# Loading the first two weight blocks of a hybrid decoder block in column halves

### Which function is being tuned?

```python
u = _rmsnorm(h, norm_mix_g[l])
z = jnp.einsum('bsd,dn->bsn', u, w_in[l])
q, k, v, pz, ga, gp = jnp.split(z, offs, axis=-1)
a = _attention_branch(q, k, v).astype(dt)          # dilations 1, 4, 16; 4 heads each
p = _pool_branch(pz, w_pool_grp[l], pool_scale[l]).astype(dt)
merged = (jax.nn.sigmoid(ga) * jnp.einsum('bsc,cd->bsd', a, w_att_out[l])
          + jax.nn.sigmoid(gp) * jnp.einsum('bsc,cd->bsd', p, w_pool_out[l]))
h = h + jnp.einsum('bsd,de->bse', merged, w_out[l])
m = _rmsnorm(h, norm_mlp_g[l])
hid = jnp.square(jax.nn.relu(jnp.einsum('bsd,df->bsf', m, w_mlp_in[l])))
h = h + jnp.einsum('bsf,fd->bsd', hid, w_mlp_out[l])
```

### Which lines change?

The two blocks k2 and q2 are laid out on the host with the first 128 columns of all eight row blocks ahead of the other 128. Each comes in two transfers of 256 KB, in the order k2 first half, q2 first half, k2 second half, q2 second half. The first halves have semaphores of their own, and a chain on columns 0 to 127 waits for that one alone. GpSimd asks for them when the second input tile is in (`x_in[1]`) and not the third (`x_in[2]`).

```diff
+HALVED = ("k2", "q2")
...
+        w_half = {name: ring(W_ORDER.index(name), "p (c k n) -> p c k n", c=2, k=8) for name in HALVED}
...
+        w_half_v = w_in.rearrange("(b p) (c k n) -> p b c k n", p=128, c=2, k=8)
...
+        half_in = {name: sem("half_in_" + name) for name in HALVED}
...
-                        loaded(pe, W_OF[kind](key))
+                        if W_OF[kind](key) in HALVED and key[2] == 0:
+                            pe.wait_ge(half_in[W_OF[kind](key)], 16)
+                        else:
+                            loaded(pe, W_OF[kind](key))
...
-                        w = w_at[W_OF[kind](key)]
+                        name = W_OF[kind](key)
+                        w = w_half[name][:, c, kc, :] if name in HALVED else w_at[name][:, kc, c * 128:(c + 1) * 128]
...
-            pool.wait_ge(x_in[2], 16)
-            weights(0)
-            weights(1)
+            pool.wait_ge(x_in[1], 16)
+            for c, ready in ((0, half_in), (1, w_of_slot)):
+                for i in range(2):
+                    name = W_ORDER[i]
+                    pool.dma_start(out=w_half[name][:, c], in_=w_half_v[:, W_IN.index(name), c]).then_inc(ready[name], 16)
```

More of the change, by code:

```diff
@@ L321, in ring @@
             return V(32 + 4 * (i % NSLOT), 4 * KB, BF16, pat, **kw)
-        w_at = {name: ring(i, k=2 if name[:2] == "po" else 8) for i, name in enumerate(W_ORDER)}
+        w_at = {name: ring(i, k=2 if name[:2] == "po" else 8) for i, name in enumerate(W_ORDER) if name not in HALVED}
+        w_half = {name: ring(W_ORDER.index(name), "p (c k n) -> p c k n", c=2, k=8) for name in HALVED}
         uTh = V(112, 32 * KB, BF16, "p (k t) -> p k t", k=8)
@@ L477, in chain @@
                             moving = uT[:, kc, T * 512:(T + 1) * 512]
-                        inst = pe.matmul(ps[:, 0:n], lhsT=w[:, kc, c * 128:(c + 1) * 128], rhs=moving, start=kc == 0, stop=kc == 7)
+                        inst = pe.matmul(ps[:, 0:n], lhsT=w, rhs=moving, start=kc == 0, stop=kc == 7)
                     elif kind == "v":
@@ L1122, in zero_rows @@
                     pool.memset(Qz[gi][rows, h, :].bitcast(F32), 0.0).then_inc(zero_set, 1)
+            w_of_slot = {name: w_ready[W_ORDER.index(name)] for name in HALVED}
             pool.dma_start(out=ident_b, in_=ident_d).then_inc(ident_in, 16)
-            pool.wait_ge(x_in[2], 16)
-            weights(0)
-            weights(1)
+            pool.wait_ge(x_in[1], 16)
[3 more added lines that the diff above has]
+                    pool.dma_start(out=w_half[name][:, c], in_=w_half_v[:, W_IN.index(name), c]).then_inc(ready[name], 16)
             zero_rows(2)
@@ L1253, in blocks_of, with block_of_w_in @@
         return np.ascontiguousarray(np.concatenate([p.reshape(k, 128, -1).transpose(1, 0, 2).reshape(128, -1) for p in parts(np.asarray(w, f)[0])]))
+    def block_of_w_in(w, name):
+        p = w[:, w_in_col(name):w_in_col(name) + 256]
+        if name not in HALVED:
+            return p
+        return p.reshape(8, 128, 2, 128).transpose(1, 2, 0, 3).reshape(128, 8, 256).transpose(1, 0, 2).reshape(1024, 256)
     common = {
-        "w_in": blocks_of(w_in, 8, lambda w: [w[:, w_in_col(name):w_in_col(name) + 256] for name in W_IN]),
+        "w_in": blocks_of(w_in, 8, lambda w: [block_of_w_in(w, name) for name in W_IN]),
         "w_att": np.ascontiguousarray(np.asarray(w_att_out, f)[0]),
```

### Where does the old version spend its time?

The page is one execution under the profiler, slowest core; times in us unless marked ns, Lnnn a source line. Parts: engine busy times, 40 slices in busy tenths (PEclk is TensorE's granted clock), DMA queues, the critical chain, the costliest instruction groups (busy, mean ns, idle before and its releaser), DMA issues.

```text
span 987.1 us, 16334 instructions; the slowest of 8 cores (985.8 to 987.1 us)
## 1 busy us (share of the span) xinstructions
PE 950.3 (96%) x5402; PEld 504.5 (51%) x5402; DVE 595.0 (60%) x821; ACT 356.7 (36%) x628; POOL 48.8 (5%) x67
## 2 busy tenths in 40 slices
PE   2899999999999999999999999999999999999997
PEld 1457877476776544444444444444444444444443
DVE  4795155687786443344577338475665838475577
ACT  4785177545776322222233330211112030202443
POOL 2211110102001000000000000000000000000000
PEclk9999999999999999999999999999999999999999
DMA  8973321304231950101394810504022050500034
GB/s 229 320 221 65 51 58 23 66 17 35 45 59 27 205 155 1 22 12 33 81 246 79 139 33 1 86 1 78 9 41 45 2 85 1 86 1 1 22 151 170
DMA packets 37679, 74.02 MB, mean 75 GB/s; under 512 B 21984, under 2 KB 21984, under 8 KB 35552
## 3 DMA queue, kind: packets, MB, share of 16 engines
q0 software_dynamic: 10368, 32.08, 20.4%
q1 hardware_dynamic: 27232, 40.90, 13.5%
HBM read 92.47 MB, written 8.39 MB: 102 GB/s over the span
## 4 chain that ended last, share of the span: by engine, by line
PE 91%; ACT 3%; DMA 2%; issue 2%; DVE 2%; SPq 0%; ACTq 0%; DVEq 0%; POOLq 0%
PE psf L434 67%; PE psf L478 8%; PE psf L482 6%; PE psf L489 3%; PE psf L512 1%; DMA arena<-w_in 1%; PE psf L560 1%; DMA arena<-xh 1%; PE psf L626 1%; ACT arena L757 1%; PE psf L554 1%; PE psf L574 1%; PE psf L592 1%; PE psf L609 1%; PE psf L503 1%
## 5 line engine op out<-in xcount | busy, mean ns | idle before, releaser
L434 PE MATMUL psf<-arena 128*128 128x512 bf16 x3072 | 663.7, 379 | 0.0
L434 PEld LDWEIGHTS psf<-arena 128*128 128x128 bf16 x3072 | 300.4, 98 | 361.5
L878 ACT ACTIVATE arena<-psf 128x512 f32<-128x512 f32 x128 | 76.4, 597 | 309.1 <-PE psf L434 309.1
L1068 DVE SCALAR_TENSOR_TENSOR arena<-psf,arena 128x512 f32<-128x512 f32 x224 | 166.9, 750 | 30.3 <-PE psf L434 11.4
L1056 DVE SCALAR_TENSOR_TENSOR arena<-psf,arena 128x512 bf16<-128x512 f32 x128 | 88.5, 692 | 135.4 <-ACT arena L878 135.4
L478 PE MATMUL psf<-arena 128*128 128x512 bf16 (+1 forms) x480 | 113.8, 378 | 4.0 <-DMA arena<-w_in 3.3
L1026 DVE TENSOR_TENSOR arena<-psf,arena 128x512 f32<-128x512 f32 x64 | 44.3, 692 | 96.6 <-PE psf L434 96.6
L863 ACT ACTIVATE arena<-psf 128x512 f32<-128x512 f32 x64 | 38.1, 597 | 118.4 <-PE psf L434 118.4
L834 ACT ACTIVATE arena<-arena 128x512 bf16<-128x512 f32 (+1 forms) x98 | 59.8, 618 | 29.5 <-DVE arena L988 18.9
L478 PEld LDWEIGHTS psf<-arena 128*128 128x128 bf16 x480 | 45.3, 99 | 47.9 <-issue 6.6
L482 PE MATMUL psf<-arena 128*128 128x256 bf16 x552 | 65.9, 273 | 0.0
(11 more groups left out here) (69 smaller groups left out, 473.9 us busy)
## 6 DMA issues: line engine op xcount, KB each, us to landing
arena<-xh SPq DMA_DIRECT2D x48, 512.0 KB, 12.1
arena<-w_m POOLq DMA_DIRECT2D x16, 1024.0 KB, 13.2
arena<-w_in POOLq DMA_DIRECT2D x20, 512.0 KB, 9.7
y<-arena SPq DMA_DIRECT2D x16, 512.0 KB, 2.6
arena<-w_out POOLq DMA_DIRECT2D x1, 2048.0 KB, 19.2
arena<-btab SPq DMA_DIRECT2D x3, 512.0 KB, 3.5
arena<-w_po POOLq DMA_DIRECT2D x4, 384.0 KB, 5.7
arena<-gmix_b SPq DMA_DIRECT2D x1, 512.0 KB, 8.7
```

The costliest lines, as they stand in the source:

```text
L434: inst = pe.matmul(o, lhsT=l, rhs=r, start=i == 0, stop=i == len(pairs) - 1)
L878: act.activation(out=rtmp[no % 2], in_=w512(ps), func=AF.Relu).then_inc(relu_done, 1)
L1068: dve.scalar_tensor_tensor(out=hbuf[s][:, hs], in0=w512(full(dve, key)), scalar=r2[:, s:s + 1], in1=hbuf[s][:, hs], op0=ALU.mult, op1=ALU. ...
```

### What were the times without the change?

| | before |
|---|---|
| median of 3 runs | 989.75 us (989.36 to 1013.11) |
| the profiled execution's own time | 988.74 us |
| its span, slowest core | 987.1 us |
| PE busy | 950.3 us, 96% |
| DVE busy | 595.0 us, 60% |
| ACT busy | 356.7 us, 36% |
| granted TensorE clock, all cores | 0.998 to 0.999 |

### What did the forecast say?

With TensorE busy for 96% of the span, only the opening could gain, at most 2.5 us; the fourth tile's delay left about 1.1 us, of which 1 us was carried to 988.8 us, 8 in 10 between 986.9 and 990.4.

### Did it help?

The kernel needs nearly the same time, 0.25% more.

| | before | changed |
|---|---|---|
| median | 989.36 us (989.12 to 1026.55, 13 runs) | 992.5 us (991.18 to 1170.19, 13 runs) |
| profiled execution's own time | 988.74 us | 991.45 us |
| span, slowest core | 987.1 us | 989.8 us |

The ratio is 1.0025, with a 95% interval of 1.0017 to 1.0034: 0.25% slower. It is within 2% but clear of the noise, and on the other side of the forecast. The wide upper ends of the ranges are executions in which a whole die ran at a lower clock; the ratio leaves those out.

What follows compares the result with a forecast made beforehand.

Steps and rivals of the forecast that it cites:

- The ceiling of the gain: First projection chain on TensorE: without any weight wait it starts at 20.6 instead of 23.09 us, at most 2.5 us gained.
- The delay of the fourth tile: Input tiles in the opening: fourth tile 1 to 1.5 us late, first chain starting near 22 us, gain about 1.1 us.
- which tiles share the engines with the weights: Transfer engines in the opening: the moved 1 MB is in flight together with the gains and the third and fourth tiles.
- I carry 1 us to the end: Behind the first chain: part of the 1.1 us gain may become ScalarE's wait for input tiles; 1 us stays.
- priced waits one for one: Steps up to the first chain: each microsecond that the fourth tile is late moves the chain by one.
- The way to the other side: Opening: third and fourth tiles 3.5 us late, chain starts near 24 us, time 991 us; chance of a slower verdict 0.01.

### Why was the prediction wrong?

The prediction was 988.8 us, 1 us faster, between 986.9 and 990.4 us; the kernel took 992.5 us, 0.25% slower than before.

**The main cause.** The request for the first two weight blocks came 3.7 us earlier, so their 1 MB shared the transfer engines with the fifth to eighth input tiles; before, the fifth and sixth were ahead of it. ScalarE squared the eighth tile at 27.9 us instead of 24.9 (medians of eight cores). TensorE then waited 1.9 to 4.5 us for the seventh turned tile instead of 0.75 to 1.2, and on four cores its granted clock fell behind that wait, which cost 1.7 us on each. On a fifth core the clock rose later than before. These five cores are 1.8 to 3.4 us longer; the other three had late tiles and kept the clock, and their spans are as before. With the column halves kept but asked for as late as before, the kernel took 988.1 us, 0.1% faster than before (interval 0.9979 to 1.0). With the whole blocks asked for early it took 990.9 us, 0.16% slower. With TensorE kept at work in the wait by twelve spare matmuls it took 989.4 us, the time of the kernel before, although the tiles were still late.

**The ceiling of the gain: right.** The prediction had the first projection chain on TensorE free to start at 20.6 us without any weight wait, against 23.09 us. It started at 21.0 us (median), and the weights were not what it waited for.

**The delay of the fourth tile: a little too large.** I took 1 to 1.5 us and a start near 22 us. The fourth tile's square moved by about 1 us (14.4 against 13.4 us, medians), and the chain gained 1.9 us, not 1.1.

**The first step that failed: which tiles share the engines with the weights.** I had the moved 1 MB in flight together with the third and fourth tiles. But its first rows moved only 4.4 us behind the request, at 12.9 us (medians of eight cores), and the fourth tile was squared at 14.4. The tiles that had to share were the fifth to eighth.

**The second: "I carry 1 us to the end", with the bytes in the queue the same.** I saw that part of the gain might turn into ScalarE's wait for tiles, but bounded that by the gain itself. The bytes are the same in sum; their order is not. Before, the last weights landed 1.4 to 3.7 us behind the eighth tile's square on all eight cores. In the changed kernel, on the four cores with the latest eighth tile (28.4 to 29.3 us), they had landed by then, within 0.1 us. So the tiles lost 3 us where I allowed 1. What a transfer that comes earlier pushes back had to be followed to the last tile that TensorE waits for, and not only to the tiles beside it.

**The third: the clock was left out.** The prediction priced waits one for one; what a longer wait does to TensorE's clock stood at nothing. Behind the longer wait the granted clock of core 1 was 0.70 of full speed between 33 and 38 us, part of it at the lower of the two levels, and a chain of 1.89 us took 3.17. The Trainium skill, "TensorE: Matmul & The Clock Gate", Part 1, says that the array drops to 1.2 GHz when it has been idle and returns to 2.4 GHz when it is busy; the four cores with the lower clock agree, and the spare matmuls that kept it at 1.00 show it.

**The way to the other side was too weak.** The rival of the forecast had the third and fourth tiles 3.5 us late and the time at 991 us. The tiles concerned were the fifth to eighth, and the clock came on top.

**What stays open.** Not every core with a long wait lost its clock: core 4 waited 2.4 us and did, cores 3 and 5 waited 2.9 and 2.7 us and did not. The runs do not say why. Up to 25 us both kernels had moved the same 3.2 MB for the tiles' queue on core 1 from 9 us on, and yet the eighth tile was 3 us apart. In the trace the semaphore of a tile is raised in sixteen steps. On core 1 the fifteenth step of the eighth tile came at 25.5 us before and 26.7 us after, the last at 26.0 and 29.0; as medians of eight cores, 24.6 and 26.7 for the fifteenth, 24.8 and 27.8 for the last. So most of the 3 us is common to the steps, and on core 1 more than half of it is the last one alone; why that one lags is open. And halves asked for early lost 0.25% where whole blocks lost 0.16%, with intervals that overlap; whether that is a difference is not settled.

### What carries over to other kernels?

Asking for a transfer earlier while the engines were full only changed who waited: name what it goes ahead of, from the time when its rows move and not from the request, and follow that to the instruction that waits for it last. Splitting it, so that the first user needs less, was the half of this change that helped (988.1 against 988.98 us, interval of the ratio 0.9979 to 1.0, so barely); asking for it early was the half that cost. And a wait of TensorE that grew by 1.4 to 3.4 us cost another 1.7 us behind it on four cores.

### What did the runs show of the hardware?

While two queues were busy, the engines took their packets in turn: in the changed kernel 203 and 201 in the same 4 us. So a queue of 2 KB rows left the input tiles 0.75 MB in that time, and one of 4 KB rows 0.48 MB, against 1.26 MB alone (core 1). Shorter rows took less from the other queue at a time, but for longer: asked for early, the halves had the eighth tile squared at 27.9 us and the whole blocks at 26.7.

Weight packets from GpSimd's queue were dear: the 100 packets of 4 KB between 17 and 21 us took 62.4% of 16 engines, 0.624 x 16 x 4 us / 100 = 0.40 us each, while the 347 of the tiles between 13 and 17 us took 0.977 x 16 x 4 / 347 = 0.18 us each, and those beside the weights 0.422 x 16 x 4 / 136 = 0.20 us. The 2 KB packets of the halves took 0.507 x 16 x 4 / 203 = 0.16 us. Why a 4 KB packet of the weights took twice the time of one of the tiles was not tested.

Twelve matmuls whose results nobody reads took 2.75 us and made the kernel 0.24% faster by the two ratios (1.0025 and 1.0001): with them the granted clock was 1.00 from 20 to 38 us on all eight cores.

TensorE's first full clock came at 25.6 to 28.5 us in the kernel before. With the whole blocks asked for early, TensorE waited 1.4 to 3.5 us behind its first chain on six cores, and there it came at 31.2 to 33.5 us.
